# Chunk matmuls in a new order, and rebuilt first, last and seam microseconds, in a ten-stage float32 network

**Profiler page.** One profiled execution on the slowest core, in us unless ns is written; L12 is line 12 of the kernel. 1 busy time (PEld: TensorE's weight loads), 2 busy tenths in 40 slices (PEclk: granted clock), 3 DMA queues, 4 the chain that ended last, 5 costly groups with the idle time before them and its releaser, 6 DMA issues.

```text
span 2123.2 us, 26642 instructions
## 1 busy us (share of the span) xinstructions
PE 1973.5 (93%) x9559; PEld 1655.5 (78%) x9559; DVE 1262.7 (59%) x1666; ACT 968.6 (46%) x1409; POOL 100.5 (5%) x112
## 2 busy tenths in 40 slices
PE   7999977999999999699999999977989999989997
PEld 6888766788878887588888888857877888877886
DVE  4554587555545557755555465887554556655554
ACT  5444434544455454754434445631264543334443
POOL 0000043000000000000000000010000011200000
PEclk9999898999999999899999999988989999999999
DMA  6556331555676555056565545420134553426453
GB/s 199 181 184 192 100 110 40 162 183 178 198 235 204 185 169 189 10 168 189 174 197 184 169 167 158 156 79 1 56 104 160 157 169 100 125 96 198 154 176 119
DMA packets 214716, 317.22 MB, mean 149 GB/s; under 512 B 16312, under 2 KB 114000, under 8 KB 214360
## 3 DMA queue, kind: packets, MB, share of 16 engines
q1 hardware_dynamic: 211584, 306.76, 45.8%
q0 software_dynamic: 2672, 8.96, 1.2%
q10 hardware_dynamic: 360, 0.14, 0.0%
HBM read 314.74 MB, written 3.16 MB: 150 GB/s over the span
## 4 chain that ended last, share of the span: by engine, by line
PE 78%; issue 10%; DVE 9%; ACT 2%; DMA 0%; ACTq 0%; DVEq 0%; POOL 0%; POOLq 0%
PE acc L709 22%; PE acc L711 22%; PE acc L710 22%; PE tp L675 4%; DVE w_lo L1672 1%; PE mx L1027 1%; PE tp L1027 1%; DVE arena L2058 1%; PE mx L867 1%; PE mx L1067 1%; PE tp L1067 1%; DVE x L1727 1%; DVE arena L1855 1%; DVE arena L2139 1%; PE mx L1138 0%
## 5 line engine op out<-in xcount | busy, mean ns | idle before, releaser
L1672 DVE TENSOR_TENSOR w_lo<-w_raw,w_hi 128x1024 fp32r<-128x1024 f32 (+1 forms) x589 | 713.9, 1220 | 555.5 <-ACT w_hi L1234 554.7
L1234 ACT ACTIVATE w_hi<-w_raw 128x1024 fp32r<-128x1024 f32 (+1 forms) x589 | 612.1, 1048 | 682.8 <-PE acc L711 667.4
L709 PE MATMUL acc<-w_hi,norm_hi 128*128 128x512 f32 (+3 forms) x1536 | 607.9, 396 | 3.6 <-DVE w_lo L1672 2.9
L711 PE MATMUL acc<-w_hi,norm_lo 128*128 128x512 f32 (+3 forms) x1536 | 597.3, 389 | 0.0
L710 PE MATMUL acc<-w_lo,norm_hi 128*128 128x512 f32 (+3 forms) x1536 | 596.8, 389 | 0.0
L709 PEld LDWEIGHTS acc<-w_hi,norm_hi 128*128 128x128 f32 x1536 | 295.3, 192 | 61.5 <-DVE w_lo L1672 3.8
L709 PE MATMUL acc<-w_hi,inner_hi 128*128 128x512 f32 (+1 forms) x864 | 337.2, 390 | 4.3 <-ACT arena L1325 4.3
L711 PEld LDWEIGHTS acc<-w_hi,norm_lo 128*128 128x128 f32 x1536 | 294.7, 192 | 59.2
L710 PEld LDWEIGHTS acc<-w_lo,norm_hi 128*128 128x128 f32 x1536 | 295.3, 192 | 56.1 <-issue 0.7
L710 PE MATMUL acc<-w_lo,inner_hi 128*128 128x512 f32 (+1 forms) x864 | 333.0, 385 | 0.0
L711 PE MATMUL acc<-w_hi,inner_lo 128*128 128x512 f32 (+1 forms) x864 | 333.0, 385 | 0.0
(11 more groups left out here) (254 smaller groups left out, 1426.0 us busy)
## 6 DMA issues: line engine op xcount, KB each, us to landing
w_raw<-in_ffn_w_gu SPq DMA_DIRECT2D x352, 256.0 KB, 3.0
w_raw<-in_ffn_w_down SPq DMA_DIRECT2D x88, 512.0 KB, 4.5
w_raw<-in_pool_w_in SPq DMA_DIRECT2D x64, 512.0 KB, 4.0
w_raw<-in_gdn_w_in SPq DMA_DIRECT2D x48, 512.0 KB, 3.7
w_raw<-in_pool_w_out SPq DMA_DIRECT2D x32, 512.0 KB, 3.8
w_raw<-in_mla_w_in SPq DMA_DIRECT2D x26, 512.0 KB, 3.6
w_raw<-in_gla_w_in SPq DMA_DIRECT2D x24, 512.0 KB, 3.6
w_raw<-in_diff_w_in SPq DMA_DIRECT2D x24, 512.0 KB, 4.6
```

The lines of the kernel that those rows point to most:

```text
L709: pe.matmul(dst, hi[:, x0:x0 + P], b_hi, start=k + kk == 0, stop=False)
L711: last = pe.matmul(dst, lo[:, x0:x0 + P], b_hi, start=False, stop=k + kk == kt - 1)
L1234: act.activation(slot(w_hi, g, i, p, 0, n), slot(w_raw, g, i, p, 0, n), ACT.Copy).then_inc(S["rounded"], 1)
L1672: dve.tensor_tensor(slot(w_lo, g, i, p, 0, n), slot(w_raw, g, i, p, 0, n), slot(w_hi, g, i, p, 0, n).bitcast(F32), ALU.subtract).then_inc( ...
```

**Starting point.**

- measured median: 2125.99 us
- the profiled execution's own time: 2125.02 us
- its span: 2123.2 us
- granted TensorE clock, mean: 0.97
- PE (TensorE matmuls) busy: 1973.5 us, 93%
- DVE (VectorE) busy: 1262.7 us, 59%
- ACT (ScalarE) busy: 968.6 us, 46%
- DMA, mean: 149 GB/s

**Task.**

```python
def first_block(x, ...):                       # DEPTH = 2
    for i in range(2):
        x = x + 0.5 * swiglu_ffn(rms_norm(x, norm_g[i, 0]), ...)
        h = rms_norm(x, norm_g[i, 1])
        x = x + (gla_mixer(h, ...) if i == 0 else diff_mixer(h, ...))
        x = x + 0.5 * swiglu_ffn(rms_norm(x, norm_g[i, 2]), ...)
    return x

def swiglu_ffn(h, w_gu, w_down):               # 1024 -> 2 x 2816 -> 1024
    gate, up = jnp.split(h @ w_gu, 2, axis=-1)
    return (jax.nn.silu(gate) * up) @ w_down

def second_block(x, ...):                      # pool, gated delta rule, latent attention, pool
    for i in range(4):
        h = rmsnorm(x, norm_g[i])
        x = x + (pool_mixer, gdn_mixer, mla_mixer)[i % 3](h, ...)
    return rmsnorm(x, final_g)
```

**Change tried.** In a chunk, all `hi*hi` and `lo*hi` matmuls come first, behind a wait for the rounding alone, and the `hi*lo` ones follow behind the wait for the subtraction. A product waits for the one block that last held its pair of banks, where it waited for all of the product before when the evacuating engine changed. At a seam, units 2 and 3 of the norm are turned inside the first product, each one unit ahead of its use; ScalarE then rounds a fourth chunk and does the squares before unit 2. At the start, `x` comes in four pieces, each followed by a chunk of weights; only the 48 rows of the first gains are turned ahead, and the other gain vectors are loaded by GpSimd's queue and turned after the first product. At the end, each half of the columns has its own squares, scaling and stores, and the table of the square root is loaded ahead.

```diff
@@ Plan, the start (SyncE)
+            for i in range(g.times):
+                self.block_at += [(g, i, part) for part in range(len(g.parts))]
...
-            sp.dma_start(x[:, :].rearrange("p (t n) -> p t n", t=TT), ...).then_inc(S["x_loaded"], 16)
+            for u in range(KD // 2):
+                cols = slice(2 * u * P, 2 * (u + 1) * P)
+                sp.dma_start(x[...][:, :, cols], t["x"][...][:, :, cols]).then_inc(S[f"x_loaded{u}"], 16)
+                load_chunk(plan.order[0], 0, u)
@@ TensorE
-            pe.wait_ge(S["vec_loaded"], 16 * VECS)
+            for _ in range(4):
+                pe.matmul(mx[:, BANK:BANK + P], ident[:, :], ident[:, :], start=True, stop=True)
+            pe.wait_ge(S["norm_rows_loaded"], 16)
+            see["rows_turned"].up(pe.transpose(mx[:, 0:norm_rows], rows[0:norm_rows, 0:P], ident[0:norm_rows, 0:norm_rows]))
+            def turn_rows():             # called after the first product of the first stage
+                pe.wait_ge(S["vec_loaded"], 16 * VECS)
+                pe.wait_ge(S["gains_ready"], 1)
+                for n, count in enumerate((P, P, GAINS - 2 * P)):
+                    last = pe.transpose(...)
...
+            def wait_bank(g, i, part):
+                n = like(i) * len(g.parts) + part
+                if n < 2 and not isinstance(i, At):
+                    if g.block0 + n >= 2:
+                        wait_evacuated(pe, *plan.block_at[g.block0 + n - 2])
+                else:
+                    wait_evacuated(pe, g, i, part, back=2)
             def product(g, i, xt, part=0, k0=0, need=None, between=None, step=1):
-                if isinstance(i, int) and i == 0 and part == 0 and g.before is not None and g.before.evac != g.evac:
-                    wait_evacuated(pe, g.before, g.before.times - 1, len(g.before.parts) - 1)
-                wait_evacuated(pe, g, i, part, back=2)
+                wait_bank(g, i, part)
...
-                    pe.wait_ge(S["split"], SLOTS + g.chunk(i, p) + 1)
+                    pe.wait_ge(S["rounded"], g.chunk(i, p) + 1)
                     for kk in range(nk):
                         if need is not None and kk % 2 == 0:
                             need(k + kk)
-                            pe.matmul(dst, hi[:, x0:x0 + P], b_hi, start=k + kk == 0, stop=False)
-                            pe.matmul(dst, hi[:, x0:x0 + P], b_lo, start=False, stop=False)
-                            last = pe.matmul(dst, lo[:, x0:x0 + P], b_hi, start=False, stop=k + kk == kt - 1)
+                        for t in (hi, lo):
+                            for tok in range(TT):
+                                pe.matmul(acc_of(...tok...), t[:, ...tok...], b_hi, start=t is hi and k + kk == 0, stop=False)
+                    pe.wait_ge(S["split"], SLOTS + g.chunk(i, p) + 1)
+                    for kk in range(nk):
+                        for tok in range(TT):
+                            last = pe.matmul(acc_of(...tok...), x_of[kk, tok], slot(w_lo, ...), start=False, stop=k + kk == kt - 1)
...
             def norm(st):
-                turn_x(st, [u for u in range(KD // 2) if (st, u) not in norm_units])
-                return lambda k: turned(norm_units[st, k // 2])
+                turn_x(st, [u for u in (0, 1) if (st, u) not in norm_units])
+                def need(k):
+                    u = k // 2
+                    if u in (1, 2):
+                        turn_x(st, [u + 1])
+                    turned(norm_units[st, u])
+                return need
@@ ScalarE (VectorE's norm alike, with its rms at the end)
             def norm(st):
                 if first_product[st].before is None:
                     see["gains_ready"].take(act)
-                norm_part(st, range(2 if st in begun else 0, KD // 2))
-                squares(st)
+                    for u in range(KD // 2):
+                        norm_part(st, [u])
+                        feed.to(u + 1)
+                    squares(st)
+                    return
+                g = first_product[st]
+                if st not in begun:
+                    norm_part(st, (0, 1))
+                feed.to(g.chunk0 + SLOTS)
+                squares(st)
+                norm_part(st, (2,))
+                if g.n > 1:
+                    feed.to(g.chunk0 + SLOTS + 1)
+                norm_part(st, (3,))
@@ the end: ScalarE's finish of the last product, and last_norm
+                if g is gemms[-1]:
+                    feed.to(g.chunk(1, 0) + SLOTS + 1)
+                    wait_evacuated(act, g, 0)
+                    half_squares(0)
+                    act.activation(warm[:, :], eps[:, :], ACT.Sqrt)
...
+            def last_norm():
+                wait_evacuated(act, gemms[-1], 1)
+                half_squares(1)              # two Squares of 128x512
+                ...
+                for tok in range(TT):        # root of the second half's sum + base of the first half
+                    last = act.activation(stat[...], stat[...], ACT.Sqrt, bias=stat[:, tok:tok + 1], scale=1.0 / DM)
+                see["stat_ready"].up(last)
+                see["rstd_ready"].take(act)
+                for tok in range(TT):        # ScalarE writes half 0, VectorE half 1; SyncE stores four pieces
+                    see["out_ready0"].up(act.activation(last_t["out"][...], last_t["xg"][...], ACT.Copy, scale=rstd[:, tok:tok + 1]))
```

More of the change, by code:

```diff
@@ L94 @@
 GAINS = 266
-VECS = 13
+VECS = 12
 HEAD = 3
@@ L179, in __init__ @@
     def __init__(self, gemms):
-        self.order, self.chunk_at, self.loads = gemms, [], []
+        self.order, self.chunk_at, self.loads, self.block_at = gemms, [], [], []
         block, loads = 0, [0] * SLOTS
@@ L311, in build @@
         one = sb("one", 1)
+        warm = sb("warm", 1)
         arena = sb("arena", ARENA)
@@ L413, in build @@
         junk = arena[:, ARENA - TT * DM:]
+        rows = arena[:, ARENA - TT * DM - 3 * P:ARENA - TT * DM]
+        norm_rows = ROWS["norm2"]
         ffn_t = tiles(dict(silu=2 * BANK, act=2 * BANK))
         pool_t = tiles(dict(u=TT * POOL_W, y=TT * POOL_W))
+        last_t = tiles(dict(g=DM, xg=TT * BANK, out=TT * DM), first=2 * TT * POOL_W)
         gla_t = tiles(dict(lr=64, lrt=2 * SEQ, w2=2 * GLA_QK, qk=2 * TT * BANK, qt=GLA_H * SEQ, kt=GLA_H * SEQ,
@@ L505, in _, with load_chunk @@
             sp.dma_start(ident[:, :], konst[:, at["ident"][0]:at["ident"][0] + P]).then_inc(S["ident_loaded"], 16)
-            sp.dma_start(x[:, :].rearrange("p (t n) -> p t n", t=TT),
-                         t["x"].rearrange("a (t p) n -> p (a t) n", p=P)).then_inc(S["x_loaded"], 16)
+            def load_chunk(g, i, p):
+                sp.wait_ge(S["split"], g.chunk(i, p) + 1)
+                for view, ap in g.pieces(i, p):
+                    sp.dma_start(view(slot(w_raw, g, i, p)), ap).then_inc(raw_loaded[plan.slot(g, i, p)], 16)
+            for u in range(KD // 2):
+                cols = slice(2 * u * P, 2 * (u + 1) * P)
+                sp.dma_start(x[:, :].rearrange("p (t n) -> p t n", t=TT)[:, :, cols],
+                             t["x"].rearrange("a (t p) n -> p (a t) n", p=P)[:, :, cols]).then_inc(S[f"x_loaded{u}"], 16)
+                load_chunk(plan.order[0], 0, u)
             for g in plan.order:
@@ L510, in load @@
                     for p in range(g.n):
[L512 to L515, removed]
+                        load_chunk(g, i, p)
+                if g is plan.order[0]:
+                    with sp.Fori(1, g.times) as i:
+                        load(At(i, 1))
+                elif g.n % SLOTS == 0 and g.times > 2:
                     with sp.Fori(0, g.times) as i:
@@ L520, in _ @@
                         load(i)
[L521 to L524, removed]
+            to = out.rearrange("a (t p) n -> p (a t) n", p=P)
+            for tok in range(TT):
+                for half in range(2):
+                    cols = slice(half * BANK, (half + 1) * BANK)
+                    see[f"out_ready{half}"].take(sp)
+                    sp.dma_start(to[:, tok, cols], last_t["out"][:, tok * DM + half * BANK:tok * DM + (half + 1) * BANK])\
+                        .then_inc(S["out_done"], 16)
+            sp.wait_ge(S["out_done"], 16 * TT * 2)
         @block.gpsimd
@@ L529, in _, with vec @@
             see = Seen()
+            def vec(row, count, ap, c0=0, cols=P):
+                pool.dma_start(rows[row % P:row % P + count, row // P * P + c0:row // P * P + c0 + cols], ap)\
+                    .then_inc(S["vec_loaded"], 16)
+            vec(ROWS["norm2"], 32, t["norm_g_2"].rearrange("b (k p) -> (b k) p", p=P))
+            vec(ROWS["scale"], 32, t["pool_scale_2"].rearrange("b (k p) -> (b k) p", p=P))
+            vec(ROWS["bgate"], 8, t["gla_b_gate"].rearrange("a b (k p) -> (a b k) p", p=P))
+            vec(ROWS["gla_o"], 2, t["gla_o_norm_g"].rearrange("a (k p) -> (a k) p", p=P))
+            vec(ROWS["gdn_o"], 2, t["gdn_norm_g_2"].rearrange("a (k p) -> (a k) p", p=P))
```

(109 more changed lines are left out.)

5 lines of the change are left out of this document (removed).

**After the run.** Run time went down by 0.95%.

The changed kernel takes 2106.36 us (median of 4 runs, 2105.75 to 2107.33) against 2126.38 us for the kernel before (4 runs, 2125.06 to 2128.81): a ratio of 0.9905, 95% interval 0.9888 to 0.9922, or 20.0 us less. The profiled execution took 2105.75 us.

The account below looks back on a forecast made before the run. TensorE was taken to bound the kernel, busy 1973.5 of 2123.2 us, leaving only idle time to win. Start 9.5, end 4.5, seams 2, bank wait 3 and w_lo 2 sum to 21 us: 2105 us predicted, 2094 to 2113 us.

Parts of the forecast that it names:

- The start: First chunk matmul from 18.57 to near 8 us, minus about 1 us for turning other gains: 9 to 10 us won.
- The end: After the last matmul, 12.8 us: half the squares and scaling and the table load leave, last store smaller; 4 to 5 us won.
- The seams: Residual waits, 11.1 us, covered under wide first products; unit 2 costs about 3 us each in gla, gdn; net 2 us won.
- The bank wait: Where TensorE waits for banks: the narrower wait gives about 3 of 4.3 us.
- The later need for w_lo: TensorE's waits for w_lo: needing it later gives about 2 of 2.9 us.
- The slow case: Chunks or unit 2 delayed 4 us at all eight seams, late gains hold TensorE 10 us: 2137 us; slower by over 0.2% 0.03.

**Why the prediction came out right, and which of its steps missed.**

The kernel went from 2126.38 to 2106.36 us; 2105 us was predicted, 2094 to 2113 us.

**Main cause.** TensorE's idle time shrank at fixed places, while its matmuls kept their pace: a chunk of twelve takes 2.72 us before (578.63 to 581.35 us) and after (2089.68 to 2092.40 us). The largest piece is the start: the first matmul of a chunk starts at 8.13 us instead of 18.57, and ffn0, the first stage, ends 8.1 us earlier. A kernel with only the new start and the new order kept 8.05 us of this and took 2115.94 us; with the old start alone put back, the first residual fell back to 175.56 us (175.30 in the kernel before, 167.23 in the changed one), and the kernel took 2112.1 us. Behind the last residual 3.7 us went (12.4 to 8.7 us), and with the narrower bank wait 4.5 us in three stages. These make 16.3 of the 19.2 us of the span; the other 2.9 us are what the seams won into wide products less what they lost into narrow ones, give or take what the clock does to gla, gdn and mla.

**The start, 9 to 10 us forecast.** The forecast took the first chunk from 18.57 to near 8 us and gave back 1 us for turning the other gains later. Place and moment are right; the size was 8.1 us. The first matmul came 10.4 us earlier, but three turnings that stood in front of it before now stand behind it:

```profile
12.70 0.60 PE L715 MATMUL tp<-ident,x 128*128 128x128 f32 x4
...
15.89 0.60 PE L715 MATMUL tp<-ident,x 128*128 128x128 f32 x4
...
21.80 0.54 PE L707 MATMUL mx<-ident,arena 128*128 128x128 f32 x3
23.00 0.73 PE L754 MATMUL acc<-w_hi,norm_hi 128*128 128x512 f32 x2 [0.66 <-ACT w_hi L1274]
```

The gains cost 1.2 us (21.80 to 23.00), as forecast; the last two units of x, about 0.45 us each by these rows, were not in the sum. The half pace at which the first chunk begins is no reason for the miss, since the kernel before had it too (0.43 us from one matmul to the next):

```profile
20.00 0.63 PE L709 MATMUL acc<-w_hi,norm_hi 128*128 128x512 f32 x1
20.43 0.63 PE L710 MATMUL acc<-w_lo,norm_hi 128*128 128x512 f32 x1
```

Three other kernels with the new start happened to run that chunk at full pace, and their ffn0 is 9.7 us shorter than before (206.1 to 196.4). The cut in the path that the forecast named (pieces of x, few gains, early table) isn't all of it: with the matmul order alone put back, the first chunks wait 2.6 us for the subtraction and ffn0 is 3.5 us longer.

**The end, 4 to 5 us forecast.** Half the squares, the table load, half the scaling and a smaller last store were to leave the path. It was 3.7 us. Squares, table load and scaling lose 3.9 us: the first store is issued 4.6 us after the last matmul starts and not 8.5. The quarter-size last store, which the forecast counted on, gave nothing: from the first issue to the end of the span are 4.5 us, before 4.4. Issuing four stores takes 1.83 us, and the span ends 2.7 us after that. The Trainium skill (ScalarE: Activation LUTs, What ACT_TABLE_LOAD costs) puts a load at about 1283 ns; the trace of before agrees, 1.28 us in the last norm, and this load is gone from the path. The drain of about 1380 ns that the same section of the Trainium skill adds to a load does not show there: the load starts at 2114.31 us, where the last square ends, and the root at 2115.60 us, right behind the load.

**The seams, 2 us net forecast.** The waits for the residual were to be covered under wide first products, and unit 2 of the norm to come about 3 us late in each narrow one. Right in both parts, the price of the narrow ones a little low. Into wide first products 0.8 to 1.6 us each are won in ffn1, ffn2, diff, ffn3 and pool0, and 0.2 us in pool1, the residual being added under chunk 0. Into the narrow ones of gla and gdn unit 2 stands behind squares and root, and TensorE waits 3.5 us. Moving only the squares behind units 2 and 3 in these two seams cut the wait to 0.5 us and took the kernel to 2098.5 us, 7.9 us less, most of it in gla and gdn (4.5 and 3.3 us shorter in the trace): this is what the change gives away there, and it can be had. The net is not resolved: with the old seams put back the kernel took 2107.02 us, 0.7 us more, and the single times overlap.

**The bank wait, 3 of 4.3 us forecast.** TensorE waits for the one block that last held its banks, where it waited for the whole product before. With the old wait put back diff, pool0 and pool1 were 1.1, 1.7 and 1.7 us longer, 4.5 us in all; that this is near the forecast is partly luck. Of the three waits that make the 4.3 us, the two in pool0 and pool1 went. The third, 1.6 us in mla, won nothing, since TensorE is still idle there for 1.51 us; diff, where there was none of them, won instead.

**The later need for w_lo, 2 of 2.9 us forecast as a term of its own.** This step failed. The forecast let the `hi*lo` matmuls come last, so that TensorE needs w_lo later. With the old order put back under the new seams, mla has 300.61 us against 300.57: the 2.5 us wait there had already gone, because the new seam rounds and splits five chunks before ScalarE's and VectorE's work on the angles. On old seams the order shortens that wait to one of 1.1 us for w_hi. The two changes overlap there and must not be added; the order earns its place at the start instead.

So the sum of 21 us held, against 19.2 us in the traces and 20.0 in the medians, because misses cancelled: the start and the end fell short by about 2 us and the term for w_lo by its 2 us, while the bank wait brought 1.5 us more and the seams about 1. That the total came so close is luck; its largest terms were right in mechanism. The slow case does not add up as the forecast has it: eight seams that lose 4 us each in place of the 2 us won, and 10 us for the gains, put on the forecast of 2105 us, give 2149 us and not 2137.

**What to carry to other kernels.**

When work at a seam is moved under the next product, ask how long that product's first chunk is: one chunk of 2.7 us hides a residual, two hide all but 0.5 us of the squares, the root and the next unit, 16 matmuls of 32 columns leave 3.5 us open, and there the part that the product reads must come before the statistics that only its evacuation reads. Two changes that take away the same wait (an earlier split, a later need) are worth that wait once. At the start, cut the loads so that the first product needs only its own, and let it begin on what is ready first.

**What the runs showed of the hardware.**

The pace at the start differs from run to run with the same instructions. In the changed kernel four transposes at 7.28 us took 1.12 us and two matmuls 1.05 us, up to 11.7 us, a pace of 0.427 us for 512 columns. In the kernel with the late squares, the same up to there, the rows are:

```profile
7.48 0.66 PE L715 MATMUL tp<-ident,x 128*128 128x128 f32 x4 [1.34 <-DMA x<-in_x]
...
8.75 0.62 PE L754 MATMUL acc<-w_hi,norm_lo 128*128 128x512 f32 x2
```

That is worth 1.6 to 1.7 us in ffn0. The profile's clock column reads 1.00 in both stretches, so here the pace has to be read from the rows. The Trainium skill (TensorE: Matmul & The Clock Gate, Part 1: The HAM clock gate) says that the number of slow matmuls at a kernel's start varies from run to run, as the monitor runs freely; the traces agree, with eight slow matmuls of 512 columns here and none there.

The narrow product does not keep or bring the clock up, busy though TensorE is. In gla of the kernel before, TensorE waited 1.38 us for the residual and then worked on the narrow product; the clock fell from 1.00 (206 to 209 us) to 0.50, with TensorE busy all the time from 209 us on (granted clock last in front of the DMA share; 0.50 is 1.2 GHz):

```profile
209.00:212.00 3.00, 3.00 (x20) 3.00 (x19) 1.66 (x4) 2.98 (x8) 0.00 (x0) 0.63 0.92 308
212.00:215.00 3.00, 3.00 (x16) 3.00 (x15) 0.70 (x2) 2.35 (x3) 0.00 (x0) 0.50 0.07 26
```

In gla of the changed kernel it was down after the wait of 3.51 us (0.50 from 204 to 207 us), and it stayed down in the rest of the narrow product, from 204.85 to 211.7 us:

```profile
207.00:210.00 3.00, 3.00 (x16) 3.00 (x16) 0.00 (x0) 0.00 (x0) 0.00 (x0) 0.50 0.00 0
...
216.00:219.00 3.00, 3.00 (x13) 2.37 (x13) 0.81 (x1) 1.06 (x1) 0.00 (x0) 0.89 0.40 150
```

The first chunk of 512 columns behind it takes 5.1 us (211.71 to 216.84) instead of 2.7.
